# Second layer's cached sequences: the two softmax components combined behind the value matmuls, in two planes

## The edit

The probabilities are turned by plain transposes against the identity, undivided; the matrix `cmat` and its VectorE work go. The value matmuls keep their number and shape, but their 32 stationary columns are now a head's two components, so 16 rows of each block of 32 are the first component's output and 16 the second's. ScalarE scales these rows by the reciprocal sum times 1 or -lam when it copies the outputs from PSUM, in two instructions instead of one. The two components' rows go out as two planes of `o_parts`, both are loaded again behind the last sample, and VectorE adds them. The turned columns of the 16 new keys go to another bank and are copied by VectorE (`read_new`) instead of ScalarE. In the last sample one of two transposes of the output projection (`turn("og", 1)`) comes behind the wait for these copies.

```diff
--- before.py
+++ after.py
@@ -207,10 +207,10 @@
         vnewb = [qbT[:, 2 * b:2 * b + 2, 0:SEQ] for b in range(2)]
         ktcb = [cut(KN, 8.5 * b, k=PAIRS, n=KEYS) for b in range(2)]
         qbb = cut(KN, 17, k=PAIRS, n=32)
-        WTW = P + NEW
-        swT = cut(KN, 18, k=3, n=WTW)
+        swT, snT = cut(RH, 0, k=2, g=2, n=P), cut(RH, 2, g=2, n=P)
         gate0 = G[0][:, :, :].rearrange("p a n -> p (a n)")
-        spr, cmat, osb = cut(gate0, 0, g=2, n=KEYS), cut(gate0, 3, g=2, n=P), cut(gate0, 4, b=4, n=2 * P)
+        spr, osb = cut(gate0, 0, g=2, n=KEYS), cut(gate0, 4, b=4, n=2 * P)
+        second_part = cut(RH, 0, n=D)
         osq = qbT[:, 4:6, 0:SEQ]
         ps = [ctx.enter_context(nc.psum_tensor(f"bank{b}", [P, NC], F32)) for b in range(8)]
 
@@ -237,7 +237,8 @@
         }
         av_rows = o["av_s"].rearrange("a s q h d -> (a s) q (h d)")
         bv_rows = o["bv_s"].rearrange("s q h d -> s q (h d)")
-        o_rows, x_scratch = i["o_scratch"].rearrange("s q g j n -> s q (g j n)"), i["x_scratch"]
+        x_scratch = i["x_scratch"]
+        o_parts = nc.dram_tensor("o_parts", (2, NSEQ, NEW, D), F32, kind="Internal").ap()
 
         def piece(w, c, s):
 
@@ -363,10 +364,11 @@
             "s_ready", "max", "neg_max", "p_ready", "reciprocal", "coefficient", "w_ready", "t_ready",
             "wt_ready", "o_ready", "o_read"))
 
-        (d_kt, d_krA, d_krV, d_q, d_s, d_mx, d_nb, d_p, d_rc, d_rs, d_cm, d_wt, d_wtr, d_o, d_or) = (
+        (d_kt, d_krA, d_krV, d_q, d_s, d_mx, d_nb, d_p, d_rc, d_rs, d_wt, d_wtr, d_wnr, d_o, d_or) = (
             sem("d_" + n) for n in ("k_transposed", "k_read_act", "k_read_dve", "q_staged", "s_ready",
-                                    "max", "neg_max", "p_ready", "reciprocal", "row_scale", "combiner", "wt_ready",
-                                    "wt_read", "o_ready", "o_read"))
+                                    "max", "neg_max", "p_ready", "reciprocal", "row_scale", "wt_ready",
+                                    "wt_read", "wt_new_read", "o_ready", "o_read"))
+        s_sum, s_last = sem("o_parts_summed"), sem("o_last_rows_out")
         d_k, d_v, d_vn, d_out = ([sem(f"d_{n}{b}") for b in range(2)] for n in ("k_in", "v_in", "vnew_in", "o_out"))
         s_osq, s_oss, s_ov, s_osr, s_og, s_oin, s_out = (sem(n) for n in (
             "o_squares", "o_sums", "o_var", "o_sqrt", "o_scaled", "o_sample_in", "y_stored"))
@@ -659,6 +661,13 @@
                     sp.wait_ge(b_s, HEAD + NT * 4)
                     load_vb(0, 0)
 
+            def rows_out_sp():
+
+                sp.wait_ge(d_or, HEAD + NSEQ)
+                for j in range(4):
+                    sp.dma_start(o_parts[1, NSEQ - 2:NSEQ, :, 2 * P * j:2 * P * (j + 1)].rearrange("s q n -> q s n"),
+                                 osb[32 * j + NEW:32 * j + 2 * NEW, 2:4]).then_inc(s_last, 16)
+
             gates(1, SL * YB, early_b)
             sp.wait_ge(s_glo[1], HEAD + PAIRS)
             sp.dma_start(kcb[0], caches["bk"][0]).then_inc(d_k[0], 16)
@@ -673,9 +682,12 @@
                     load(SL * YB)
                     load(SL * YB + 1)
             load_vb(NSEQ - 1, 1)
-            for q in range(2):
-                sp.wait_ge(d_out[q], 16 * 4 * NSEQ // 4)
-            sp.dma_start(obuf[:, NT, :], o_rows.rearrange("s q n -> (s q) n")).then_inc(s_oin, 16)
+            rows_out_sp()
+            sp.wait_ge(d_out[0], 16 * 8 * NSEQ // 4)
+            sp.wait_ge(d_out[1], 16 * 8 * NSEQ // 4 - 16 * 4)
+            sp.wait_ge(s_last, 16 * 4)
+            sp.dma_start(obuf[:, NT, :], o_parts[0].rearrange("s q n -> (s q) n")).then_inc(s_oin, 16)
+            sp.dma_start(second_part, o_parts[1].rearrange("s q n -> (s q) n")).then_inc(s_oin, 16)
             load(SL * YB + 2)
             load(SL * YB + 3)
             sp.wait_ge(s_tr, tr_of["og"][-1][0] + 1)
@@ -730,7 +742,6 @@
             pool.wait_ge(s_stored["bk"], 32)
             wait_group_read(pool, "q2b", ("s", 1))
             zero(qbb)
-            zero(swT[:, :, P:WTW])
             pool.wait_ge(b_t, HEAD + NT * PAIRS)
             pool.wait_ge(b_o, HEAD + NT * PAIRS - 1)
 
@@ -738,10 +749,11 @@
 
                 q = s // 2 % 2
                 pool.wait_ge(d_or, s + (HEAD + 2))
-                for j in range(4):
-                    heads = slice(2 * P * j, 2 * P * (j + 1))
-                    pool.dma_start(o_rows[s:s + 2, :, heads].rearrange("s q n -> q s n"),
-                                 osb[32 * j:32 * j + NEW, 2 * q:2 * q + 2]).then_inc(d_out[q], 16)
+                for c in range(2 if s < NSEQ - 2 else 1):
+                    for j in range(4):
+                        heads, r = slice(2 * P * j, 2 * P * (j + 1)), 32 * j + NEW * c
+                        pool.dma_start(o_parts[c, s:s + 2, :, heads].rearrange("s q n -> q s n"),
+                                     osb[r:r + NEW, 2 * q:2 * q + 2]).then_inc(d_out[q], 16)
 
             for n in range(NSEQ):
                 stage_new(n, n % 2, kbT, qbT, ktcb, qbb, d_q, d_s)
@@ -1065,6 +1077,7 @@
                 for g in range(2):
                     act.wait_ge(d_nb, s * 2 + (HEAD + g + 1))
                     act.wait_ge(d_wt, s + HEAD)
+                    act.wait_ge(d_rc, s * 2 + (HEAD + g - 1))
                     nc.scalar.activation(spr[:, g, :], ps[2 + g][:, 0:KEYS], ACT.Exp, bias=small[:, 18 + g:19 + g],
                                          scale=SCALE, accum_out=small[:, 20 + g:21 + g]).then_inc(d_p, 1)
 
@@ -1080,8 +1093,7 @@
                     head_root(slice(0, NT * PAIRS), 1)
                 act.wait_ge(d_wt, s + (HEAD + 1))
                 act.wait_ge(d_o, s + HEAD)
-                nc.scalar.activation(swT[:, 0:2, 0:P], ps[4][:, 0:2 * P].rearrange("p (k n) -> p k n", k=2), ACT.Copy)
-                nc.scalar.activation(swT[0:NEW, 2, 0:P], ps[4][0:NEW, 2 * P:3 * P], ACT.Copy).then_inc(d_wtr, 1)
+                nc.scalar.activation(swT, ps[4][:, :].rearrange("p (k g n) -> p k g n", k=2, g=2), ACT.Copy).then_inc(d_wtr, 1)
                 if s == NT:
                     nc.scalar.activation(small[:, 5:6], const[:, C_ID:C_ID + 1], ACT.Exp)
                 if more:
@@ -1097,8 +1109,12 @@
                     h_high("yb", 0)
                 act.wait_ge(d_o, s + (HEAD + 1))
                 if s >= 4:
-                    act.wait_ge(d_out[s // 2 % 2], s // 4 * 64)
-                nc.scalar.activation(osb[:, s % 4], ps[5][:, 0:2 * P], ACT.Copy).then_inc(d_or, 1)
+                    act.wait_ge(d_out[s // 2 % 2], s // 4 * 128)
+                act.wait_ge(d_rs, s * 2 + (HEAD + 2))
+                for g in range(2):
+                    scale = small[:, 24 + 2 * (s % 2) + g:25 + 2 * (s % 2) + g]
+                    ins = nc.scalar.activation(osb[:, s % 4, P * g:P * (g + 1)], ps[5][:, P * g:P * (g + 1)], ACT.Copy, scale=scale)
+                ins.then_inc(d_or, 1)
 
             def head_root(columns, n):
                 act.wait_ge(s_ov, n)
@@ -1121,7 +1137,7 @@
             h_high("yb", 2)
             for k in (5, 6, 7):
                 silu(1, k)
-            act.wait_ge(s_oin, 16)
+            act.wait_ge(s_sum, 1)
             squares(NT)
             h_high("yb", 3)
             h_high("yb", 4)
@@ -1143,7 +1159,7 @@
                 dve.wait_ge(s_dve, chain[0])
 
             for s in (a_gg, a_ex, a_mul, a_or, c_ex, c_mul, c_od, c_krV, b_mx, b_nb, b_rc, b_c1, b_w, d_mx, d_nb, d_rc, d_rs,
-                      d_cm, d_krV, s_oss, *s_glo):
+                      d_krV, d_wnr, s_oss, *s_glo):
                 dve.sem_inc(s, HEAD)
             nc.vector.memset(cT[:, :, ROWS:32], 0.0).then_inc(s_cz, 1)
             nc.vector.memset(epsilon[:, :], EPS).then_inc(s_cz, 1)
@@ -1627,11 +1643,14 @@
                     dve.wait_ge(d_p, s * 2 + (HEAD + g + 1))
                     nc.vector.reciprocal(small[:, 22 + g:23 + g], small[:, 20 + g:21 + g]).then_inc(d_rc, 1)
                     dve.wait_ge(d_rc, s * 2 + (HEAD + g + 1))
-                    nc.vector.tensor_tensor(small[:, 24 + g:25 + g], small[:, 22 + g:23 + g], sgn[:, :], ALU.mult)\
-                        .then_inc(d_rs, 1)
-                    dve.wait_ge(d_rs, s * 2 + (HEAD + g + 1))
-                    nc.vector.tensor_scalar(cmat[:, g, :], const[:, C_PAIR + P * g:C_PAIR + P * (g + 1)],
-                                            small[:, 24 + g:25 + g], None, ALU.mult).then_inc(d_cm, 1)
+                    scale = small[:, 24 + 2 * (s % 2) + g:25 + 2 * (s % 2) + g]
+                    nc.vector.tensor_tensor(scale, small[:, 22 + g:23 + g], sgn[:, :], ALU.mult).then_inc(d_rs, 1)
+
+            def read_new(s):
+
+                dve.wait_ge(d_wt, s + (HEAD + 1))
+                dve.wait_ge(d_o, s + HEAD)
+                nc.vector.tensor_copy(snT[0:NEW], ps[6][0:NEW, 0:2 * P].rearrange("p (g n) -> p g n", g=2)).then_inc(d_wnr, 1)
 
             def head_sums(t):
 
@@ -1667,6 +1686,8 @@
             dve.wait_ge(b_o, HEAD + NT * PAIRS - 1)
             for s in range(NSEQ):
```

(27 more changed lines are left out.)

## The program it belongs to

```python
def _diff_block(q, q_pos, k, v, k_pos, lam):
    s = jnp.einsum('bqhcd,bkhcd->bhcqk', q, k, preferred_element_type=jnp.float32) * (DA_HEAD_DIM ** -0.5)
    mask = (k_pos[None, :] // CHUNK) <= (q_pos[:, None] // CHUNK)
    s = jnp.where(mask, s, MASK_VALUE)
    p = jax.nn.softmax(s, axis=-1)
    w = p[:, :, 0] - lam * p[:, :, 1]
    return jnp.einsum('bhqk,bkhe->bqhe', w, v.astype(jnp.float32))
...
        o = _sweep(lambda qb, pb: _diff_block(qb, pb, kb_all, vb_all, k_pos, lam), q, q_pos)
        o = (_rmsnorm(o, p['subln_b'][j]) * (1.0 - lambda_init)).astype(x.dtype)
        y = jnp.dot(o.reshape(b, t, DA_WIDTH) * jax.nn.silu(g), p['w_out_b'][j])
```

## Where the time went without the edit

| | before |
|---|---|
| time, median of 3 | 908.44 us (907.69 to 908.54) |
| span of the profiled execution | 904.9 us |
| TensorE (PE) busy | 871.7 us, 96% |
| VectorE (DVE) busy | 483.3 us, 53% |
| ScalarE (ACT) busy | 406.3 us, 45% |
| granted TensorE clock | 1.000 |
| bytes moved | 138.59 MB, mean 153 GB/s |

### Profiler output for the unedited kernel

One profiled execution on the slowest core, in us unless ns is written; L12 is line 12 of the kernel. 1 busy time (PEld: TensorE's weight loads), 2 busy tenths in 40 slices (PEclk: granted clock), 3 DMA queues, 4 the chain that ended last, 5 costly groups with the idle time before them and its releaser, 6 DMA issues.

```text
span 904.9 us, 14975 instructions
## 1 busy us (share of the span) xinstructions
PE 871.7 (96%) x5794; PEld 679.2 (75%) x5794; DVE 483.3 (53%) x897; ACT 406.3 (45%) x891; POOL 31.0 (3%) x79
## 2 busy tenths in 40 slices
PE   5999999999999999999999999999999999899997
PEld 4677676777677777676888888888868888777785
DVE  4452433223288888586338624342376666477835
ACT  5341122112277676575336511342156566557622
POOL 0000000000000000120000000000000000022000
PEclk9999999999999999999999999999999999999999
DMA  9966554775331201597233225252221120397522
GB/s 307 367 218 236 201 194 144 289 295 179 121 114 47 72 24 47 193 360 287 70 111 123 71 74 205 70 176 80 70 71 47 27 94 28 117 308 287 190 96 117
DMA packets 72916, 138.59 MB, mean 153 GB/s; under 512 B 4368, under 2 KB 31376, under 8 KB 72720
## 3 DMA queue, kind: packets, MB, share of 16 engines
q1 hardware_dynamic: 69360, 126.60, 40.5%
q0 software_dynamic: 3200, 11.01, 3.3%
q10 hardware_dynamic: 288, 0.04, 0.0%
HBM read 121.38 MB, written 16.25 MB: 152 GB/s over the span
## 4 chain that ended last, share of the span: by engine, by line
PE 86%; DVE 6%; ACT 3%; issue 3%; DMA 1%; SPq 1%; ACTq 0%; DVEq 0%
PE bank L1721 20%; PE bank L1723 19%; PE bank L1722 19%; PE bank L1794 3%; PE bank L1771 2%; PE bank L1899 2%; PE bank L2050 2%; PE bank L1918 2%; PE bank L1910 2%; PE bank L2066 2%; PE bank L1978 2%; PE bank L1957 1%; DMA arena<-in_mod_w_a 1%; PE bank L2118 1%; PE bank L2059 1%
## 5 line engine op out<-in xcount | busy, mean ns | idle before, releaser
L1721 PE MATMUL bank<-w_parts,h_parts 128*128 128x512 f32 x640 | 256.2, 400 | 2.5 <-DVE h_parts L1229 2.3
L1723 PE MATMUL bank<-w_parts,h_parts 128*128 128x512 f32 x640 | 249.7, 390 | 0.0
L1722 PE MATMUL bank<-w_parts,h_parts 128*128 128x512 f32 x640 | 249.5, 390 | 0.0
L784 ACT ACTIVATE w_parts<-arena 128x1024 fp32r<-128x1024 f32 (+1 forms) x64 | 67.0, 1048 | 182.8 <-PE bank L1723 178.7
L1223 DVE TENSOR_TENSOR w_parts<-arena,w_parts 128x1024 fp32r<-128x1024 f32 (+1 forms) x64 | 77.8, 1215 | 131.4 <-ACT w_parts L784 131.1
L1721 PEld LDWEIGHTS bank<-w_parts,h_parts 128*128 128x128 f32 x640 | 120.2, 188 | 35.2 <-issue 11.2
L1723 PEld LDWEIGHTS bank<-w_parts,h_parts 128*128 128x128 f32 x640 | 120.1, 188 | 26.0
L1722 PEld LDWEIGHTS bank<-w_parts,h_parts 128*128 128x128 f32 x640 | 120.4, 188 | 22.8
L1721 PE MATMUL bank<-h_parts,w_parts 128*128 128x320 f32 x256 | 89.6, 350 | 1.5 <-ACT arena L904 0.8
L1723 PE MATMUL bank<-h_parts,w_parts 128*128 128x320 f32 x256 | 79.2, 309 | 0.0
L1722 PE MATMUL bank<-h_parts,w_parts 128*128 128x320 f32 x256 | 79.0, 308 | 0.0
(11 more groups left out here) (174 smaller groups left out, 1182.4 us busy)
## 6 DMA issues: line engine op xcount, KB each, us to landing
arena<-in_w_in_a SPq DMA_DIRECT2D x32, 512.0 KB, 4.0
arena<-in_mod_w_b SPq DMA_DIRECT2D x12, 1024.0 KB, 6.4
arena<-in_mod_w_a SPq DMA_DIRECT2D x10, 1024.0 KB, 10.1
arena<-in_mod_w_kv SPq DMA_DIRECT2D x8, 1024.0 KB, 6.3
arena<-in_cache_a_k SPq DMA_DIRECT2D x16, 512.0 KB, 6.1
arena<-in_cache_a_v SPq DMA_DIRECT2D x16, 512.0 KB, 5.1
arena<-in_w_kv_b SPq DMA_DIRECT2D x16, 512.0 KB, 3.8
arena<-in_w_in_b SPq DMA_DIRECT2D x16, 512.0 KB, 3.9
```

The source lines that it names most:

```text
L784: nc.scalar.activation(whl[:, n % 2, 0, a:D], wraw[n % 2][:, a:D], ACT.Copy).then_inc(s_whi, 1)
L1721: mm(out, ah, wh, start=start, stop=False)
L1722: mm(out, ah, wl, start=False, stop=False)
L1723: return mm(out, al, wh, start=False, stop=stop)
```

## Measured

The kernel now needs 0.53% more time.

The changed kernel takes 912.35 us (median of 4, 911.08 to 914.32) against 908.18 us of the kernel before: the ratio is 1.0053, 95% interval 1.0038 to 1.0068. It is slower by half a per cent, about 4 us.

A forecast was written before the change was run, and what follows sets the result against it. The prediction took TensorE as the chain of waits in the samples' steady stretch, and the output's way out and in as ending last behind them. -3.0 + 2.1 = -0.9 us gave 907.5 us, range 905.3 to 910.2.

The forecast's parts named there:

- the outputs' way: Output out and in again, ending last behind the last sample: addition 1.23 us, doubled copy some 0.2, second load 0.2.
- 5.6 us less of TensorE's work: Combining matmuls replaced by plain transposes: about 0.7 us less per sample, 5.6 us over eight if all counted.
- -3.0 + 2.1 us: Forecast sum: 3.0 us gained in the samples, 2.1 us given back behind the last sample, -0.9 us in all.
- six plain transposes cost half of the combining matmuls: TensorE per sample: six transposes should take 0.72 us where the combining matmuls take 1.43 us.
- 3.0 us of this would count: Samples' loop: 3.0 us of the 5.6 us saved on TensorE kept as gain, an estimate.
- ScalarE's longer output copy in the first samples: First samples: ScalarE's queue closes the loop and its output copy becomes two instructions; no separate size given.
- VectorE's new copy in the last: Last samples: VectorE's new copy stands before the normalisation and the maximum; no separate size given.
- full DMA queues: Samples' steady stretch: DMA at 364 GB/s, share 1.03, second plane adds writes, so key buffers come later than TensorE wants.
- its slower ending at 910.5 us: Samples gain nothing under full DMA queues, whole tail paid, second plane's rows late: about 910.5 us; chance of slower 0.27.
- the double copy: Behind the last sample: output copy in two instructions, some 0.2 us more on the outputs' way.
- The second load: Behind the last sample: loading the second output plane again, 0.2 us.
- the output transposes behind the last copies cost 0.5 us: Last sample: transpose put behind the last copies costs about 0.5 us, half of the eight transposes' 1.06 us.

## Looking back

### Why the prediction was wrong

The forecast was 907.5 us, a little faster; the kernel took 912.35 us, 4.2 us slower and outside the range. The main cause is that the change made two stretches behind the samples longer, whose work ends last there: the last sample by 2.25 us and the outputs' way through memory by 2.5 us, while the samples' loop, for which the forecast had 5.6 us less of TensorE's work, became only 0.9 us shorter. In place of the forecast's -3.0 + 2.1 us the traces have -0.9 + 4.75 us, 3.85 of the 4.2 us measured. Without the second plane's load and addition the kernel was 0.30% faster than the changed one, with the last sample's order put back 0.24%, with both 0.45%; the whole loss is 0.53%.

- That six plain transposes cost half of the combining matmuls was right: 1.43 us became about 0.7 us per sample.
- That 3.0 us of this would count was the first step that failed: 0.9 us did. The forecast named what would take the rest (ScalarE's longer output copy in the first samples, VectorE's new copy in the last, full DMA queues) but priced none of it. It reckoned from a turn in which TensorE had no gap, and in the kernel before the first turns already closed through VectorE and ScalarE, at 6.17 us. With half of the combining left out of the kernel before, and nothing added, such a turn was still 6.00 us, the samples' stretch fell by 1.7 us only and the time by 1.5 us. The longer output copy, 0.51 us in place of 0.27 us, then cost nothing that shows, since these turns are 6.00 us in the changed kernel too, where the scores wait for VectorE's key copies. VectorE's new copy of 0.41 us, ahead of its norms and maximum, did: the last two turns are 0.40 and 0.32 us longer than with half of the combining and no such copy. 0.9 us was left.
- That full DMA queues would hold the samples back, the ground for its slower ending at 910.5 us, was not seen: the DMA share stayed at 1.03, and no wait of TensorE among the samples is put down to a DMA.
- That the outputs' way was the critical one behind the samples was right, and it was sized too small: 1.6 us with the double copy, against 2.5 us without it. The second load was taken at 0.2 us and cost 1.0 us, a transfer of 512 KB behind another of that size on the same queue; with both loads waited for and the addition left out, the squares began 8.3 us behind the last copy, against 7.3 us before. The doubled writes cost nothing that shows: with one load and no addition it was 7.1 us. The addition with its wait was 1.5 us, near the 1.23 us forecast.
- That the output transposes behind the last copies cost 0.5 us was a term of the right kind and too small: the stretch grew by 2.25 us, 1.9 us of it by the changed order. The sum had no term for the clock. TensorE idled 1.80 us for the prompt tiles' norms, which VectorE's new copy holds up, and 0.70 us for ScalarE's copy; behind these waits the granted clock fell to 0.50, so that the four transposes took 1.12 us and the value matmuls 2.50 us instead of 1.65 us. With the order put back they took 1.65 us, and the kernel was 2.2 us faster than the changed one.
- A second fall of the clock is a matter of the execution. In the profiled one the half clock behind the wait for the sample tile cost another 1.6 us. That execution was the slowest of its four; idle matmuls in the gap kept the clock up in the trace without making the median measurably faster, and with the last sample's order put back a gap of 2.27 us left the clock at 1.00. Still, the mean granted clock was 0.992 to 0.994 in all four executions of the changed kernel, and 0.996 to 1.000 in all 37 of the kernel before that ran beside the experiments. What such falls are worth in the 4.2 us stays open, as do the 0.7 us (give or take 1.0) that remain with both places put back.

The Trainium skill, page "TensorE: Matmul & The Clock Gate", section "What's actually happening", has the engine's clock at 1.2 or 2.4 GHz by how busy the engine was shortly before. The trace agrees: granted 1.00 while the matmuls ran on, 0.50 from 838 to 840 us behind the waits of 1.80 and 0.70 us. Its section "What you observe" has the rise to the full clock come at a place that varies from run to run. Here it is the fall that varies: of two gaps of like length, 2.46 and 2.27 us, one ended at half and the other at full clock.

### What to carry to other kernels

An engine that shows no gap in one turn is not yet the only limit of the loop: look at every turn, and lay the next loop, through the other engines, beside it, since a saving brings no more than the distance to that loop. Work moved behind the last turn of a pipeline costs its full length where nothing else ends later and, where TensorE idles for it, perhaps the clock as well, so a saving per turn has to be set against what the end pays once. An added input of a final step is priced by its landing, not by its issue.

### What was unexpected of the hardware

- An fp32 matmul of 128x128 against data shows two records of 0.11 to 0.12 us each on the chain, a transpose of the same size against the identity one of 0.11 us.
- Behind waits of 1.80 and 0.70 us, with only four transposes between them, the granted clock fell to 0.50 for some 3 us; the value matmuls behind them took 2.50 us instead of 1.65 us, and 2.74 to 2.94 us in the three other traces with these waits.
- A second load of 512 KB, issued 0.39 us behind the first on the same queue and ahead of two weight loads, had both in 1.0 us later than the one load of before: 8.31 against 7.29 us from the last output copy to the squares.
